# The last expert tile finished in its slots and scattered to the outputs, the other tiles weighted in their slots and added up by gathering transfers

## What was changed

The token's number, its two places and its two probabilities now travel with its row in 8 more columns of the scratch slots. VectorE works out each slot's weight from them, and applies it where it multiplies gate and up, so that the rows of `scratch_out` are weighted already. GpSimd's gathers add them to `X2` as they land; a token without a row there reads a row of zeros. The two gathers of one token tile follow each other. For the last expert tile the residual rows of the slots' tokens are gathered from a stored copy (`scratch_x2`), the tokens' other expert rows are added to them by a gather, VectorE adds the last down projection, and the tile is scaled as a sixth tile and scattered to `y_prompt` and `y_sample`. Token tiles go to `y_sample` in plain stores before that scatter, which overwrites the rows of the last expert tile's tokens. The roots are made in two parts, and the check on a full expert stands behind them. The diff is cut; left out are the buffers, the semaphores, and the path that runs when an expert has more tokens than slots.

```diff
+    scratch_x = nc.dram_tensor("scratch_x", (SPARE + 2 * NT * P, W), F32).ap()
+    scratch_x2 = nc.dram_tensor("scratch_residual", (T, D), F32).ap()
+    scratch_places = nc.dram_tensor("scratch_places", (T, 2), I32).ap()
     scratch_out = nc.dram_tensor("scratch_out", (NTILES * CAP, D), F32).ap()
...
         steps = dict(rows=slot_rows, gate=lambda t: gate_or_up("gate", t), up=lambda t: gate_or_up("up", t), turn=slot_turn, down=slot_down)
-        def turn_last():
-
-            pe.wait_ge(last_known, 1)
-            pe.wait_ge(col_d, LAST_TURN + 1)
-            pe.wait_ge(col_a, LAST_TURN + 1)
-            for t in range(NT):
-                last = nc.tensor.transpose(banks[:, t // 3, P * (t % 3):P * (t % 3) + P], LAST[t], ident[:])
-            last.then_inc(last_turned, 1)
...
-            if (kind, t) == ("rows", LAST_TURN):
-                turn_last()
-
-        for t in range(NT):
-            if t == 2:
-                pe.wait_ge(out_d, NTILES)
-                pe.wait_ge(out_a, NTILES)
-            if t >= 3:
-                pe.wait_ge(t_combined, t - 2)
-            for half in range(2):
-                pe.wait_ge(last_gated, half + 1)
-                last = mm(banks[:, SPREAD_BANK[t] + half, :], TURNED[:, t, :], GATED[:, 512 * half:512 * half + 512], start=True, stop=True)
-            last.then_inc(last_full, 1)
-
 
...
-        general_passes(sp, sp_pass)
-        for t in range(NT):
-            sp.wait_ge(fin_ready, t + 1)
-            dst = a["y_sample"][0, P * t:P * (t + 1), :] if t < NS else a["y_prompt"][0]
-            sp.dma_start(dst, X2[:, t, :]).then_inc(out_done, 16)
...
+        most_of[sp] = most_known(sp)
+        y_rows = lambda t: a["y_sample"][0, P * t:P * (t + 1), :] if t < NS else a["y_prompt"][0]
+        for t in range(NS):
+            if t in BY_SCALAR:
+                sp.wait_ge(xn_ready, NT + BY_SCALAR.index(t) + 1)
+            else:
+                sp.wait_ge(fin_ready, BY_VECTOR.index(t) + 1)
+            sp.dma_start(y_rows(t), FIN[t]).then_inc(out_done, 16)
...
         def squares(t):
             act.wait_ge(x2_ready, t + 1)
             act_done(A(SQ3, X2[:, t, :], ACT.Square, accum_out=small[:, t:t + 1]))
-            act.sem_inc(x2_squared, 1)
+            act.sem_inc(sq_ready, 1)
+            act.dma_start(scratch_x2[P * t:P * t + P, :], X2[:, t, :]).then_inc(x2_out, 16)
...
         steps = dict(rows=slot_columns, gate=slot_tanh, up=lambda t: None, turn=slot_hidden, down=slot_out)
         for kind, t in MOE_STEPS:
             steps[kind](t)
+            if (kind, t) == ("gate", 2):
+                act.wait_ge(routing, GATHER_KNOWN)
+                act.dma_start(scratch_places.rearrange("(t p) k -> p t k", p=P), CIDG).then_inc(x2_out, 16)
...
+            act.wait_ge(t_y_in[t], 32)
...
+        def last_square(half):
+            ns = slice(512 * half, 512 * half + 512)
+            act.wait_ge(last_summed, half + 1)
+            A(SQ_LAST[:, ns], LAST_ROWS[:, ns], ACT.Square, accum_out=small[:, NT + half:NT + half + 1]).then_inc(sq_ready, 1)
+
+        def final_scale(t):
+            j = BY_SCALAR.index(t)
+            act.wait_ge(rms_ready, len(ROOT_PARTS) + 1 + (t >= 3))
+            act.wait_ge(pool_step, POOL_STEPS + j + 1)
+            A(FIN[t], FIN[t], ACT.Copy, scale=small[:, 16 + t:17 + t]).then_inc(xn_ready, 1)
+
+        for t in range(3):
+            final_square(t)
+        last_square(0)
+        final_square(3)
+        final_square(4)
+        final_scale(0)
+        last_square(1)
+        final_scale(2)
+        final_scale(3)
...
+            going(cp(NROWS[:, lo:hi, D + 3:D + 5], ROUTE[:, 2:4, lo:hi].rearrange("p k t -> p t k")))
...
+            done(cp(NROWS[:, lo:hi, D + 1:D + 3], CIDX[:, lo:hi, :]))
...
-                done(ts(u, u, float(NTILES * CAP - 1), None, ALU.min))
-                done(cp(CIDG[:, :, k], u))
-                done(ts(LAST_AT[:, :, k], u, -float(CAP * (NTILES - 1)), None, ALU.add))
                 done(ts(v, past, 0.0, None, ALU.is_lt))
-                done(tt(WP[:, k, :], weight, v, ALU.mult))
+                done(stt(IN_LAST[:, :, k], u, ZERO_ROWS, v, ALU.is_ge, ALU.mult))
+                done(stt(u, u, -ZERO_ROWS, v, ALU.add, ALU.mult))
+                done(ts(CIDG[:, :, k], u, ZERO_ROWS, None, ALU.add))
                 done(ts(past, past, float(CAP), None, ALU.add))
...
         def slot_columns(t):
+            if t:
+                dve.wait_ge(row_in[t % 2], 16 * rows_loaded[t])
+                going(cp(PAY[:, t, :], ROWS2[:, t % 2, D:W]))
...
-            tt(HID[:, t % 3, :], HID[:, t % 3, :], banks[:, (2, 3, 7)[u % 3], :], ALU.mult).then_inc(gu_free, 1)
+            stt(HID[:, t % 3, :], HID[:, t % 3, :], SLOT_W[:, t:t + 1], banks[:, (2, 3, 7)[u % 3], :],
+                ALU.mult, ALU.mult).then_inc(gu_free, 1)
...
+        def slot_weights(t):
+            at, p = PAY[:, t, 1:3], PAY[:, t, 3:5]
+            if t == 0:
+                dve.wait_ge(pay_in, 16)
+            dve.wait_ge(dve_step, steps_so_far())
+            going(ts(PAY_SUM, p[:, 0:1], p[:, 1:2], 1e-30, ALU.add, ALU.max))
+            for k in range(2):
+                going(ts(PAY_TMP[:, k:k + 1], at[:, k:k + 1], SLOT_ROW[:, t:t + 1], p[:, k:k + 1], ALU.is_equal, ALU.mult))
+            dve.wait_ge(dve_step, steps_so_far())
+            going(V_.reciprocal(PAY_SUM, PAY_SUM))
+            done(tt(PAY_TMP[:, 0:1], PAY_TMP[:, 0:1], PAY_TMP[:, 1:2], ALU.add))
+            done(ts(SLOT_W[:, t:t + 1], PAY_TMP[:, 0:1], PAY_SUM, 0.5, ALU.mult, ALU.mult))
...
                 if t == NTILES - 1:
-                    tt(GATED[:, ns], banks[:, 5 + half, :], GAIN[:, ns], ALU.mult).then_inc(last_gated, 1)
-                    dve.wait_ge(last_gated, half + 1)
+                    if half == 0:
+                        dve.wait_ge(last_in, 32)
+                    done(tt(GATED[:, ns], banks[:, 5 + half, :], GAIN[:, ns], ALU.mult))
                     dve.sem_inc(emptied, 1)
+                    tt(LAST_ROWS[:, ns], LAST_ROWS[:, ns], GATED[:, ns], ALU.add).then_inc(last_summed, 1)
+                    if half == 0:
+                        dve.wait_ge(t_sq, 3)
+                        final_roots(0, 3)
+                        dve.sem_inc(rms_ready, 1)
                     continue
...
-        def last_tile_rows():
-
-            for t in (0, 1, 2, 4, 3):
-                other = TURNED[:, 3, :] if t == 3 else LAST[3]
-                going(ts(LAST[t], PLACES, LAST_AT[:, t, 0:1], WP[:, 0, t:t + 1], ALU.is_equal, ALU.mult))
-                done(ts(other, PLACES, LAST_AT[:, t, 1:2], WP[:, 1, t:t + 1], ALU.is_equal, ALU.mult))
-                done(tt(LAST[t], LAST[t], other, ALU.add))
...
+            done(tt(x, IN_LAST[:, NT - 1, 0:1], IN_LAST[:, NT - 1, 1:2], ALU.add))
+            done(ts(y, SPARE_ROW, -float(SPARE), None, ALU.add))
+            done(stt(PROMPT_KEPT, x, float(NOWHERE), y, ALU.mult, ALU.add))
+
...
+            number = PAY[:, NTILES - 1, 0:1]
+            x, y, z = (LAST_TMP[:, j:j + 1] for j in range(3))
+            dve.wait_ge(dve_step, steps_so_far())
+            going(ts(LAST_ID, number, -1.0, 0.0, ALU.add, ALU.max))
...
             dve.sem_inc(last_known, 1)
-
-        def keep_last():
-
-            dve.wait_ge(last_turned, 1)
-            for bank, ts_ in enumerate((slice(0, 3), slice(3, NT))):
-                n = ts_.stop - ts_.start
-                going(cp(TURNED[:, ts_, :], banks[:, bank, 0:P * n].rearrange("p (a b) -> p a b", a=n)))
...
-            dve.sem_inc(last_kept, 1)
-
-        def combine(t):
-            dve.wait_ge(t_y_in[t], 32)
-            for k in range(2):
-                y = YR_P[:, k, :] if t == NT - 1 else YR[:, t, k, :]
-                done(stt(X2[:, t, :], y, WP[:, k, t:t + 1], X2[:, t, :], ALU.mult, ALU.add))
-
-        def add_last(t):
-            dve.wait_ge(last_full, t + 1)
-            b = SPREAD_BANK[t]
-            done(tt(X2[:, t, :], X2[:, t, :], banks[:, b:b + 2, :].rearrange("p b c -> p (b c)"), ALU.add))
-            dve.sem_inc(t_combined, 1)
+            done(stt(y, number, -1.0, x, ALU.add, ALU.add))
+            going(cp(LAST_SAMPLE, y))
+            done(ts(z, y, float(SAMPLE), 2.0 * NOWHERE, ALU.is_lt, ALU.mult))
+            done(stt(LAST_PROMPT, y, -float(SAMPLE), z, ALU.add, ALU.add))
+
+        def last_others():
+            dve.wait_ge(pay_in, 32)
+            done(tt(LAST_OTHER, LAST_PLACES[:, 0:1], LAST_PLACES[:, 1:2], ALU.min))
+            dve.sem_inc(last_known, 1)
+
+        def final_roots(lo, hi):
+            mean, half, y, u = (small[:, b + lo:b + hi] for b in (8, 32, 16, 24))
+            done(ts(mean, small[:, lo:hi], 1.0 / D, EPS, ALU.mult, ALU.add))
+            done(ts(y.bitcast(I32), mean.bitcast(I32), -0.5, float(0x5f3759df), ALU.mult, ALU.add))
+            done(ts(half, mean, -0.5, None, ALU.mult))
+            for _ in range(3):
+                done(tt(u, y, y, ALU.mult))
+                done(tt(u, u, half, ALU.mult))
```

(127 more changed lines are left out.)

100 lines of the change are left out of this document (56 added, 44 removed).

## What the kernel has to compute

```python
combine = jnp.sum(jax.nn.one_hot(top_i, N_EXPERTS) * (top_v / jnp.sum(top_v, -1, keepdims=True))[..., None], axis=-2)
hid = silu(einsum('bld,edf->blef', h, w_gate)) * einsum('bld,edf->blef', h, w_up)     # D 1024, D_FF 512
moe = einsum('blef,efd->bld', hid * combine[..., None], w_down)
x = x + gate2 * moe
y = x * lax.rsqrt(jnp.mean(x * x, axis=-1, keepdims=True) + EPS) * final_norm_g     # y_prompt, y_sample
```

## Where the time went without the edit

| what | value |
|---|---|
| time of the profiled execution | 1290.31 us |
| its span | 1288.6 us |
| TensorE matmul busy | 1193.2 us, 93% of the span |
| VectorE busy | 543.0 us, 42% |
| ScalarE busy | 217.7 us, 17% |
| GpSimd busy | 220.1 us, 17% |
| moved to and from HBM | 190.19 MB read, 28.38 MB written |
| mean granted clock of TensorE | 0.975 of full speed |

### One profiled run, no edit

The page is one execution under the profiler, slowest core; times in us unless marked ns, Lnnn a source line. Parts: engine busy times, 40 slices in busy tenths (PEclk is TensorE's granted clock), DMA queues, the critical chain, the costliest instruction groups (busy, mean ns, idle before and its releaser), DMA issues. The chain is left out here.

```text
span 1288.6 us, 15070 instructions
## 1 busy us (share of the span) xinstructions
PE 1193.2 (93%) x5900; PEld 582.5 (45%) x5900; DVE 543.0 (42%) x1255; ACT 217.7 (17%) x533; POOL 220.1 (17%) x329
## 2 busy tenths in 40 slices
PE   4799999999998999999999999999879999999993
PEld 3346554464855544444444444445543333333331
DVE  5585728749444313332212322434781321121246
ACT  4021021103352322212210100201100000000001
POOL 3029200010089330000000123320120000000030
PEclk9899999999999999999999999999899998999997
DMA  9431410140310181101203567662189999999972
GB/s 309 178 127 19 90 66 21 66 66 1 131 53 21 66 317 42 66 12 55 66 2 129 179 199 285 201 228 98 59 306 365 401 373 368 388 371 387 388 299 84
DMA packets 94158, 221.73 MB, mean 172 GB/s; under 512 B 7464, under 2 KB 9272, under 8 KB 93568
## 3 DMA queue, kind: packets, MB, share of 16 engines
q1 hardware_dynamic: 78000, 173.37, 37.5%
q0 software_dynamic: 14128, 41.01, 10.7%
q10 hardware_dynamic: 1952, 6.31, 1.2%
HBM read 190.19 MB, written 28.38 MB: 170 GB/s over the span
## 5 line engine op out<-in xcount | busy, mean ns | idle before, releaser
L882 PE MATMUL banks<-wring,HT 128*128 128x512 f32 x480 | 215.7, 597 | 0.0
L1122 PE MATMUL banks<-REG 128*32 128x512 f32 x1008 | 177.2, 595 | 1.4 <-DMA REG<-w_gate 1.4
L673 PE MATMUL banks<-wring,HT 128*128 128x512 f32 (+1 forms) x400 | 159.4, 558 | 0.5 <-ACT REG L1431 0.5
L1015 PE MATMUL banks<-wring,REG 128*128 128x512 f32 x320 | 139.4, 594 | 1.5 <-DVEq L433 1.5
L882 PEld LDWEIGHTS banks<-wring,HT 128*128 128x128 f32 x480 | 87.7, 190 | 95.2 <-issue 92.8
L673 PEld LDWEIGHTS banks<-wring,HT 128*128 128x128 f32 x400 | 76.2, 192 | 78.4 <-issue 75.3
L1015 PEld LDWEIGHTS banks<-wring,REG 128*128 128x128 f32 x320 | 60.1, 190 | 78.2 <-issue 76.2
L1122 PE MATMUL banks<-wring,REG 128*32 128x512 f32 x432 | 80.5, 621 | 3.7 <-DMA REG<-w_gate 3.7
L1122 PEld LDWEIGHTS banks<-REG 128*32 128x32 f32 x1008 | 47.3, 110 | 68.5 <-issue 66.9
L1037 PE MATMUL banks<-wring,REG 128*128 128x512 f32 x160 | 69.7, 593 | 0.0
L2128 DVE TENSOR_REDUCE REG<-banks 128x1 f32<-128x640 f32 (+1 forms) x40 | 26.8, 712 | 72.5 <-PE banks L956 72.5
(11 more groups left out here) (406 smaller groups left out, 1509.6 us busy)
## 6 DMA issues: line engine op xcount, KB each, us to landing
wring<-w_in SPq DMA_DIRECT2D x11, 2048.0 KB, 7.8
REG<-w_down SPq DMA_DIRECT2D x10, 2048.0 KB, 18.2
REG<-w_gate SPq DMA_DIRECT2D x9, 2048.0 KB, 24.4
HT<-w_ada SPq DMA_DIRECT2D x8, 2048.0 KB, 8.5
REG<-w_up SPq DMA_DIRECT2D x8, 2048.0 KB, 20.2
wring<-w_up SPq DMA_DIRECT2D x7, 2048.0 KB, 16.4
scratch_x<-REG POOLq DMA_DIRECT2D x17, 512.0 KB, 10.4
wring<-w_gate SPq DMA_DIRECT2D x4, 2048.0 KB, 17.7
```

Of the source, the lines that this page charges most:

```text
L673: last = mm(out[:, 0:cols], HT[:, k, P * t:P * t + P], w[:, k, 0:cols], start=k == 0, stop=k == KD - 1)
L882: last = mm(chan.bank(), HT[:, k, P * (i % NT):P * (i % NT) + P], gate[1][:, k, :], start=k == 0, stop=k == KD - 1)
L1015: last = mm(out, x[:, k, P * t:P * t + P], w[:, k, :], start=k == 0, stop=k == 3)
L1122: last = mm(out[js, :], columns(k)[:, js], ws[j == 3][:, k, cols], start=k == 0, stop=k == ks - 1)
```

## Expected

The prediction took TensorE, busy 97.96 of 100 us, to bound the expert stage, and only the tail to count behind the last down projection. 1290.7 - 10.5 (tail) + 2 (early delay) = 1282 us, range 1273 to 1297.

## Measured

New time over old: 1.0075, so slower.

The changed kernel took 1301.93 us (median of 6 runs, 1300.97 to 1305.94) against 1291.41 us of the kernel before (6 runs, 1290.25 to 1295.47, the three given above among them). The ratio is 1.0075, interval 1.0058 to 1.0093: slower by 10.5 us. The profiled execution has a span of 1299.1 us against 1288.6.

The account below looks back on a forecast made before the run.

Parts of the forecast that it names:

- the scatter at the end: After the fourth sample tile's store, the last scatter takes 1.3 us to issue and some 5 to land.
- the store of the fourth sample tile: Behind the last scalings, this tile is stored by about 1270.5 us, and only then does the last scatter go out.
- the price of an adding gather: Behind the last down projection, accumulating gathers take 1.4 us each, and the last lands near 1262 us.
- the forecast gain of 10.5: In the tail behind the last down projection, an end near 1278 us means 10.5 us less.
- the predicted end at 1278 us: End of the span after the last scatter lands, near 1278 us, before the early delay is added.
- the early delay: Early in the expert stage, VectorE's slot numbers, first weights and a load wait cost 2 us, passed on whole.
- the eleven: Accumulating gathers in the tail, from 1239.6 us, at 1.4 us each.
- the roots ahead of the branch: In the tail, roots taken ahead of the branch in two parts; the chain behind it showed 2.99 and 1.97 us idle.
- The other side that was named: Gathers twice as long, last landing near 1275, early delay 8 us: 1298 us; slower by over 0.5% had chance 0.17.

Follow-up runs that it names:

- changed kernel with an early GpSimd: The changed kernel without its three scatters and also without GpSimd's late waits for scaled tiles and stores: 1292.75 us, ratio 0.9997 to the kernel before.
- the kernel before with earlier sums: The kernel before with roots, scaling and stores ahead of the branch, a root chain of 12 operations and VectorE's weighted sums moved up: 1285.44 us, ratio 0.9942.

## Looking back

### Why the prediction was wrong

**The outcome and its main cause.** The change was forecast to save 8.7 us (1282 us) and cost 10.5. The main cause is that the changed kernel makes GpSimd the engine that acts last; that its gathers add as they land is a second cause of about the same size (7.9 us, below). Where GpSimd acts late, the program ended about 9 to 11 us after its last act, with nothing else left to do, while the kernel before ends 3.5 us after its last plain store is issued and GpSimd has long been done. Two pairs of kernels that differ in this alone show it. One wait added at the end of GpSimd's program in the kernel before, with no data moved, made it 7.1 us slower (1300.84 against 1293.71 us). The changed kernel without its scatters (the prompt tile in a plain store, the last expert tile's rows left out) took 1302.15 us while GpSimd still waited at the end, and 1292.75 us without those waits, ratios of 1.0071 and 0.9997 to the kernel before. In the profiled executions of these two the stage behind the last hidden columns differs by 7.5 us. Either of the two causes taken out alone brings the time back to that of the kernel before. The Trainium skill, "Runtime: NRT & Kernel Launch", section "The ~15µs preamble/postamble breakdown", lists a barrier behind the kernel that waits for all engines and gives it about 1.5 us; the traces agree that the end waits for the last engine, but the 9.4 us after GpSimd's last act are far more than that figure, and no row shows what fills them.

**The step that failed: the scatter at the end.** The sum took the last scatter at 1.3 us to issue and some 5 to land, and put the end near 1278 us (its own terms, the store of the fourth sample tile by 1270.5 and these two, give 1276.8). In the trace the scatter's issue starts at 1288.75 us, lands after 3.2 us, and the span ends at 1299.1. Waiting for the landing was counted, and more of it than it took. The end of the program behind GpSimd was not counted, since the kernel before has no row in which GpSimd works late. Its rows could not have priced it.

**The step that missed by the most: the price of an adding gather.** The prediction took 1.4 us for each of the gathers that add as they land, close to a plain one and without a row for it, and so had the last land near 1262 us. GpSimd's issue takes 1.55 us, but the transfers set the pace: with the DMA engines full they deliver 211 GB/s where plain gathers deliver 406, so one takes about 2.5 us. The last landed at about 1275.7, when the fifth square starts. With the ten gathers made plain, which leaves the expert rows out of the sum, the kernel took 1294.0 us instead of 1301.9. So about 8 us of the forecast gain of 10.5 went here. The Trainium skill, "Collectives: The Full Stack", section "The bandwidth ceiling: the fold count and why AG ≠ RS ≠ AR", says of another transfer that adds that it reaches about half the rate because the add needs two source reads; the ratio here (406 / 211 = 1.92) agrees, though no run separates the reads. It isn't enough to go back to VectorE for these sums: with plain gathers and the ten sums on VectorE the changed kernel took 1301.81 us, as slow as with the adding ones.

**How the miss adds up.** From the predicted end at 1278 us (the 2 us of the early delay were added apart) to 1299.1 it is 21.1 us. The gathers' last landing came 13.7 later than predicted (1275.7 against 1262). About 3 of it are there because the first gather of the eleven starts at 1242.6 instead of 1239.6: in this execution all work from the router on lies 3.3 us later than before, and 1.1 more were lost up to the last hidden columns. (The row at 1239.59 that the prediction started from is the second gather; the first starts at 1238.27.) From there to the last scatter 9.7 us were predicted (1262 to 1271.7, the predicted end less 1.3 and 5) and 13.0 taken (to 1288.75), in which stand the stalled first roots (below), the last half tile, the second roots and the wait for the sample stores. From the scatter to the end 6.3 were predicted and 10.4 taken. 13.7 + 3.3 + 4.1 = 21.1. The end behind GpSimd is only 4 of these, since the prediction had charged a landing there; but set against the kernel before it costs 6.9, because there the end follows the issue of the last store by 3.5 us.

**What held: the early delay.** About 2 us were charged for VectorE's slot numbers, the first tile's weights and the wait for a small load, and taken to pass on whole since TensorE has no slack. The wait is there (2.47 us ahead of the first weights). From the router to the last hidden columns the profiled executions of the changed kernel and its variants took a median of 321.3 us (seven, 319.3 to 323.4), and those of the kernel before and its variants without an added delay 319.7 (six, 318.5 to 320.3): 1.6 us, with some overlap. "Passed on whole" was too strong: forty operations added at that place in the kernel before (7.48 us) made it 4.2 us slower by the medians.

**What held: the roots ahead of the branch.** The idle times of 2.99 and 1.97 us in the root chain, which stood behind the check on a full expert, were counted as removed by the change. Moving the chain ahead of the branch in the kernel before, with nothing else of the change, took 1291.35 us against 1293.31, ratio 0.9982 with an interval that excludes 1, and the idle times are gone from its trace but for 1.33 us of waiting for the last square. The Trainium skill, "Runtime: NRT & Kernel Launch", section "Instruction fetch mechanics", says that a taken branch to code that was not fetched ahead makes the engine wait; idle time behind the branch alone agrees with that, but no run here shows a fetch.

**A new stall on the path, whose cost isn't shown.** In the changed kernel two operations of VectorE on 128 x 3 numbers, at the start of the first roots, take 1.18 and 2.22 us, and end together with a product on GpSimd. The prediction has no such term. With GpSimd's products taken out they take 0.17 us each, and the time stays at 1302.75 us. The Trainium skill, "SBUF — State Buffer", section "SBUF: two separate sides", says that the two engines share a port pair, and that against some of VectorE's instructions the one that starts first holds it for the whole instruction; the rows agree. The stall is on the path: behind these roots VectorE adds the second half of the last tile, its square starts at 1279.12 us and the second roots at 1280.20, while the fifth tile's square is done by 1276.9. In the profiled execution without the products the last gather landed 1.4 us later behind the last hidden columns, and the second roots, 2.8 us behind the start of its square, waited for it; so a gain would not have shown there. With the same 2.8 us the second roots of the changed kernel could start at 1278.6 without the stall, so an estimate of its cost from these rows is 1.6 us.

**The other side that was named.** The strongest case that the prediction made against itself had gathers twice as long, the last landing near 1275 and 1298 us in all. Its landing is right to within 1 us, and its total is near, but by a wrong sum: it charged 8 us for the early delay, of which about 2 came, and nothing for the end behind GpSimd.

**What stays open.** What the chip does in the 9 to 11 us behind GpSimd's last act is not in the trace. VectorE, ScalarE and SyncE acting late don't bring it about: in the kernel before VectorE ends its last scaling and SyncE issues its last store 3.5 us ahead of the end, and in the changed kernel with an early GpSimd ScalarE's last scaling ends 5.4 us ahead of it. Whether it happens with less work on GpSimd earlier, or with TensorE as the last engine, wasn't tried. Nor was the change with plain gathers and an early GpSimd together: the two losses were each removed alone.

### What to carry to other kernels

Look at which engine acts last, waits included, and not only at when the last bytes land: here a single late wait on GpSimd cost 7 us, so its last act belongs well ahead of the end, with plain stores from SyncE behind it. Where two of the scalings in the kernel before with earlier sums went by GpSimd, its products ended 15 us ahead of the end, and no such loss showed (1285.95 us against 1285.44). A transfer that adds as it lands takes work off VectorE, but price it by bytes at half the plain rate where the DMA engines are full. Small reorderings that keep the work on the engines it is on (sums moved under the last matmuls, roots ahead of the branch) gave 0.6% here (ratio 0.9942), where the large rework gave nothing.

### What the runs showed of the hardware that was not expected

- The program ended 9.3 to 11.0 us after GpSimd's last act, in the traces where that act is shown and late: 9.4 us after a scatter's issue in the changed kernel, 10.7 in the kernel before with one scatter, and 11.0 after a bare wait. In the changed kernel and in the one with the bare wait, the last 7 to 8 us hold no counted instruction and no transfer.
- Gathers that add into SBUF moved 211 GB/s with the DMA engines full, plain ones of the same rows 406 GB/s. GpSimd's issue of one took 1.55 us instead of 0.94.
- Operations of VectorE on 128 x 3 numbers, 0.17 us alone, took 1.18 and 2.22 us while GpSimd multiplied two 128 x 1024 tiles.
- VectorE stood idle for 2.99 and 1.97 us around a branch whose body wasn't run; with the same operations ahead of it, for 1.33 us (a wait for the last square) and not at all. What it does in that time the trace doesn't show.
